# Gate and up projections of a SwiGLU layer by one level of Strassen products, with the down projection as a stage of its own

**Profile.** How to read it: one execution, slowest core, us unless ns; L and a number is a source line. 1 busy time by engine, 2 the same in 40 slices (tenths; PEclk the granted TensorE clock), 3 DMA queues, 4 the chain that set the end, 5 groups by cost and what they waited for, 6 DMA issues and landing times.

```text
span 2784.4 us, 34128 instructions
## 1 busy us (share of the span) xinstructions
PE 2762.0 (99%) x12553; PEld 2297.3 (83%) x12553; DVE 1313.0 (47%) x2343; ACT 951.6 (34%) x1604; POOL 3.2 (0%) x12
## 2 busy tenths in 40 slices
PE   8999999999999999999999999999999999999998
PEld 7888888888888888887888888888888888888886
DVE  3557775333333445567543434344444443444436
ACT  4334543323232333454432323223222222232323
POOL 0000000000000000000000000000000000000000
PEclk9999999999999999999999999999999999999999
DMA  4332223333333332333333333333333333333332
GB/s 160 97 92 76 76 76 91 96 94 98 98 98 95 94 128 98 98 121 99 106 99 99 98 91 97 98 98 90 99 97 98 98 96 94 97 98 98 97 93 90
DMA packets 137961, 272.61 MB, mean 98 GB/s; under 512 B 8908, under 2 KB 8996, under 8 KB 136996
## 3 DMA queue, kind: packets, MB, share of 16 engines
q1 hardware_dynamic: 137476, 268.55, 32.0%
q0 software_dynamic: 416, 3.15, 0.3%
HBM read 267.47 MB, written 4.19 MB: 98 GB/s over the span
## 4 chain that ended last, share of the span: by engine, by line
PE 97%; DVE 2%; ACT 0%; issue 0%; DMA 0%; DVEq 0%; ACTq 0%
PE bank L386 30%; PE bank L388 30%; PE bank L387 30%; PE bank L401 2%; PE bank L403 2%; PE bank L402 2%; PE bank L508 1%; PE bank L494 0%; DVE y_out L1462 0%; PE bank L624 0%; PE bank L596 0%; DVE h_lo L1032 0%; PE bank L482 0%; PE bank L481 0%; PE bank L438 0%
## 5 line engine op out<-in xcount | busy, mean ns | idle before, releaser
L1009 DVE SCALAR_TENSOR_TENSOR w_lo<-raw,par,w_hi 128x512 fp32r<-128x512 f32 x672 | 503.5, 751 | 904.3 <-ACT w_hi L702 903.1
L386 PE MATMUL bank<-h_hi,w_hi 128*128 128x512 f32 x2368 | 925.9, 391 | 0.0
L388 PE MATMUL bank<-h_hi,w_lo 128*128 128x512 f32 x2368 | 921.8, 389 | 0.0
L387 PE MATMUL bank<-h_lo,w_hi 128*128 128x512 f32 x2368 | 921.7, 389 | 0.0
L702 ACT ACTIVATE w_hi<-raw,par 128x512 fp32r<-128x512 f32 x672 | 486.7, 725 | 1095.7 <-PE bank L388 1007.2
L388 PEld LDWEIGHTS bank<-h_hi,w_lo 128*128 128x128 f32 x2368 | 444.4, 188 | 93.3
L386 PEld LDWEIGHTS bank<-h_hi,w_hi 128*128 128x128 f32 x2368 | 444.7, 188 | 90.2 <-issue 0.2
L387 PEld LDWEIGHTS bank<-h_lo,w_hi 128*128 128x128 f32 x2368 | 444.8, 188 | 89.8
L1007 DVE TENSOR_TENSOR w_lo<-raw,w_hi 128x512 fp32r<-128x512 f32 x320 | 221.3, 693 | 470.0 <-ACT w_hi L702 469.7
L702 ACT ACTIVATE w_hi<-raw 128x512 fp32r<-128x512 f32 x320 | 201.7, 631 | 551.5 <-PE bank L388 549.4
L386 PE MATMUL bank<-act_t,w_hi 128*128 128x512 f32 x704 | 274.0, 389 | 1.9 <-issue 1.6
(11 more groups left out here) (195 smaller groups left out, 2155.6 us busy)
## 6 DMA issues: line engine op xcount, KB each, us to landing
raw<-in_w_gate_up_dram SPq DMA_DIRECT2D x176, 512.0 KB, 3.7
raw<-in_w_in_dram SPq DMA_DIRECT2D x136, 512.0 KB, 3.7
raw<-in_w_down_dram SPq DMA_DIRECT2D x88, 512.0 KB, 3.6
raw<-in_w_out_dram SPq DMA_DIRECT2D x32, 512.0 KB, 3.6
raw<-in_w_conv_o_dram SPq DMA_DIRECT2D x16, 512.0 KB, 3.7
raw<-in_w_attn_o_dram SPq DMA_DIRECT2D x16, 512.0 KB, 3.6
raw<-in_w_xkv_dram SPq DMA_DIRECT2D x16, 512.0 KB, 3.5
x_nat<-in_x_dram SPq DMA_DIRECT2D x4, 1024.0 KB, 6.1
```

The source lines that it names most:

```text
L386: pe.matmul(o_, w_hi[:, s, c], hi, start=(k == 0), stop=False)
L387: pe.matmul(o_, w_hi[:, s, c], lo, start=False, stop=False)
L388: mm = pe.matmul(o_, w_lo[:, s, c], hi, start=False, stop=(k == n - 1))
L1009: nc.vector.scalar_tensor_tensor(w_lo[:, s, :], src, g[:, k:k + 1], w_hi[:, s, :], ALU.mult, ALU.subtract).then_inc(s_lo, 1)
```

**Timings so far.**

- median of 3 runs: 2786.31 us (2784.8 to 2786.5)
- profiled execution: 2786.28 us, span 2784.4 us
- PE busy: 2762.0 us, 99%
- PE weight loads busy: 2297.3 us, 83%
- VectorE (DVE) busy: 1313.0 us, 47%
- ScalarE (ACT) busy: 951.6 us, 34%
- the chain that ended last: PE 97%, DVE 2%
- DMA: 272.61 MB, mean 98 GB/s
- mean granted clock of TensorE: 0.997 of full speed

**Computes.**

```python
def rms_norm(x, g):
    xf = x.astype(jnp.float32)
    y = xf * lax.rsqrt(jnp.mean(xf * xf, axis=-1, keepdims=True) + EPS)
    return (y * g.astype(jnp.float32)).astype(x.dtype)

def swiglu(h, w_gate_up, w_down):
    gu = h @ w_gate_up
    g, u = gu[..., :D_FF], gu[..., D_FF:]
    return (jax.nn.silu(g) * u) @ w_down
...
        h = h + memory_cross_attention(rms_norm(h, g_xattn[l]), mem_n, w_xq[l], w_xkv[l], w_xo[l])
        h = h + swiglu(rms_norm(h, g_ffn[l]), w_gate_up[l], w_down[l])
    return rms_norm(h, g_final)
```

**Patch.** The gate and up weights of column tile 4 + b form a 2x2 block matrix: even and odd 128-row tiles of the contraction against gate and up. The input, with the norm's gain now multiplied in ahead, is split in the same way against the two halves of the positions. The product of the two is formed with seven products of half size (`P1`, `P2`, `P6`, `P7`, `Q5`, `P4`, `P3`), each of 8 tile pairs, three matmuls and 256 columns. Weight sums are formed in the raw buffers by VectorE, the input combinations `s1` to `s4` once. Four products accumulate in one PSUM region, of which ScalarE copies the state in between. The hidden tiles are stored to memory, the residual as well; both are loaded again for the down projection, which runs as 2 halves of the contraction by 4 groups of 22 blocks. The first four tile pairs are computed as before.

```diff
+def cycle_products(b):
+    more = b + 1 < BLOCKS
+    return [("P2", b), ("P6", b)] + [("P1", b + 1)] * more + [("P7", b)] + [("Q5", b + 1)] * more + [("P4", b), ("P3", b)]
...
+        braw = [at(f"braw{i}", (64, 96)[i] * KB, [P, 4, KP, P]) for i in range(2)]
...
+        def operand(name, kp):
+            if name in ("P1", "P2", "P4"):
+                kt, n = 2 * kp + (name != "P1"), slice(TH * (name == "P4"), TH * (name == "P4") + TH)
+                return h_hi[:, kt, n], h_lo[:, kt, n]
+            i = {"Q5": 0, "P6": 1, "P7": 2, "P3": 3}[name]
+            return s_hi_[i][:, kp, :], s_lo_[i][:, kp, :]
...
 # SyncE: the loads
+            def block_load(b, q):
+                if b == 0:
+                    sp.wait_ge(s_lo, B_U0 + 8 + 2 * q + 2)
+                elif b == 1:
...
+                else:
+                    sp.wait_ge(s_blo, NUMBER[("P7", "P4", "P3")[0 if q == 1 else 2 if q == 3 else 1], b - 2] + 2)
+                col = (4 + b) * P + FF * (q % 2)
+                sp.dma_start(braw[b % 2][:, q, :, :], halves[q // 2][:, :, col:col + P]).then_inc(s_braw[b % 2][q], 16)
...
+            def hidden_load(h):
+                n = place(h)
+                if h >= len(PLACES):
+                    sp.wait_ge(s_used, B_DOWN + 3 * HH + n + 1 - (G_DOWN + 3))
+                elif h < 4:
+                    sp.wait_ge(s_bused, NUMBER["Q5", BLOCKS - 1] + 2)
+                elif h < 8:
+                    sp.wait_ge(s_bused, NUMBER["P6", BLOCKS - 1] + 2)
+                elif h < 12:
+                    sp.wait_ge(s_bused, NUMBER["P7", BLOCKS - 1] + 2)
+                else:
+                    sp.wait_ge(s_bused, HALVES)
+                sp.wait_ge(s_hsp[h % 2], 16 * (h // 2 + 1))
+                sp.dma_start(PLACES[n].bitcast(F32), hid_dram[h]).then_inc(s_hld[n], 16)
...
+            for p in range(RAW):
...
+                sp.dma_start(raw[:, p, :, :], wd[256 * p:256 * p + 256, 0:512].rearrange("(b p) n -> p b n", p=P)).then_inc(s_raw[p], 16)
+            for h in range(len(PLACES)):
+                hidden_load(h)
+            for i in range(2):
+                sp.wait_ge(s_hsp[i], 16 * (HT // 2))
+            for c in range(4):
+                sp.dma_start(acc[:, 4 * c:4 * c + 4, :], acc_dram[c]).then_inc(s_ald[c], 16)
+            for hh in range(2):
+                for c in range(4):
+                    for p in range(HH // 2):
+                        if hh or c or p >= RAW:
+                            down_load(hh, c, p)
...
 # GpSimd: the stores
+            for c in range(4):
+                pool.wait_ge(s_hs, KT + 4 * c + 4)
+                pool.dma_start(acc_dram[c], acc[:, 4 * c:4 * c + 4, :]).then_inc(s_asp[c], 16)
+            for h in range(HT):
+                pool.wait_ge(s_alo, h + 1)
+                pool.dma_start(hid_dram[h], hid_t[:, h % 2, :, :].bitcast(F32)).then_inc(s_hsp[h % 2], 16)
...
 # TensorE
+            def product(name, b):
...
+                n, on = NUMBER[name, b], name in ("P6", "P7", "P4", "P3")
+                for half in range(2):
+                    pe.wait_ge(s_blo, n + half + 1)
+                    w_h, w_l = slot_hi[(n + half) % SLOTS], slot_lo[(n + half) % SLOTS]
+                    for q in range(4):
+                        u_h, u_l = operand(name, 4 * half + q)
+                        pe.matmul(r[:, 0:TH], w_h[:, q, :], u_h, start=(not on and half == 0 and q == 0), stop=False, skip_group_check=on)
+                        pe.matmul(r[:, 0:TH], w_h[:, q, :], u_l, start=False, stop=False, skip_group_check=on)
+                        mm = pe.matmul(r[:, 0:TH], w_l[:, q, :], u_h, start=False, stop=(half == 1 and q == 3), skip_group_check=on)
+                    mm.then_inc(s_bused, 1)
...
 # VectorE: one pair of column tiles
+            def sum_x1(b):
+                dve.wait_ge(s_braw[b % 2][1], 16 * (b // 2 + 1))
+                dve.wait_ge(s_blo, NUMBER["P1", b] + 2)
+                w = braw[b % 2]
+                nc.vector.tensor_tensor(w[:, 0, :, :], w[:, 0, :, :], w[:, 1, :, :], ALU.add).then_inc(s_x1, 1)
...
+            for b in range(BLOCKS):
+                for name, n in cycle_products(b):
+                    block_lo(name, n)
+                    if name == "P2":
+                        sum_x3(b)
+                        if b:
+                            gate_second(b - 1)
...
+                    if name == "P6":
+                        if b:
+                            up_first(b - 1)
+                        sum_x4(b)
+                        if b:
+                            up_scaled(b - 1)
+                    if name == "P1":
+                        if b:
+                            hidden_out(b - 1)
+                        sum_x1(n)
+                    if name == "P7":
...
+                        gate_first(b)
+                        if b:
+                            hidden_lo(3 + b)
+                    if name == "Q5":
+                        sum_x2(n)
+                    if name == "P4":
+                        up_second(b)
```

More of the change, by code:

```diff
@@ L46 @@
 FF = -(-8 * D // (3 * 256)) * 256
-FG = FF // 512
+HT = FF // P
+HH = HT // 2
 EPS = 1e-6
@@ L86 @@
 G_U0 = G_G0 + 1
-G_FFN = G_U0 + 1
-G_LAST = G_FFN + 6 * (FG - 1)
+G_DOWN = G_U0 + 1
+G_LAST = G_DOWN + 4
 RAW = 4
 SPL = 4
+KP = KT // 2
+TH = SEQ // 2
+BLOCKS = HT - 4
+SLOTS = 8
 XUNITS = XH * TT
@@ L99, in x_units, with product_counts @@
     return range(min(first[0], XUNITS), min(first[1], XUNITS)) if k >= 1 else range(0)
+def cycle_products(b):
+    more = b + 1 < BLOCKS
+    return [("P2", b), ("P6", b)] + [("P1", b + 1)] * more + [("P7", b)] + [("Q5", b + 1)] * more + [("P4", b), ("P3", b)]
+def product_counts():
+    order = [("P1", 0), ("Q5", 0)]
+    for b in range(BLOCKS):
+        order += cycle_products(b)
+    return {p: 2 * n for n, p in enumerate(order)}, 2 * len(order)
 def rope_table():
@@ L191, in build, with weights, place @@
         assert o <= size, o
+        snap = [[ssq[:, 0:TH], ssq[:, TH:SEQ], mask[:, :]], [snap1[:, i, :] for i in range(3)]]
+        odd_h = [v[:, :, :].rearrange("p (k e) n -> p e k n", e=2) for v in (h_hi, h_lo)]
+        slot_hi = [w_hi[:, i, :].rearrange("p (k n) -> p k n", k=4) for i in range(4)]
+        slot_lo = [w_lo[:, i, :].rearrange("p (k n) -> p k n", k=4) for i in range(4)]
+        for i in range(4):
+            ks, ns = slice(4 * (i // 2), 4 * (i // 2) + 4), slice(TH + P * (i % 2), TH + P * (i % 2) + P)
+            slot_hi.append(odd_h[0][:, 0, ks, ns])
+            slot_lo.append(odd_h[1][:, 0, ks, ns])
+        def operand(name, kp):
[4 more added lines that the diff above has]
+            return s_hi_[i][:, kp, :], s_lo_[i][:, kp, :]
+        def weights(name, b):
+            return braw[b % 2][:, {"P1": 0, "Q5": 0, "P6": 0, "P4": 0, "P7": 1, "P2": 2, "P3": 3}[name], :, :]
+        NUMBER, HALVES = product_counts()
+        SNAP_A, SNAP_B, SNAP_C = 0, 1, 2
+        PLACES = [s_res[:, i, :, :] for i in range(12)] + [h_both[:, :, k, :] for k in range(0, KT, 2)]
+        PLACES += [h_both[:, :, k, :] for k in range(1, KT, 2)] + [s_res[:, i, :, :] for i in (14, 15)]
+        def place(h):
+            return h if h < len(PLACES) else h - len(PLACES)
+        hid_dram = nc.dram_tensor("hidden_spilled", [HT, P, 2, SEQ], F32, kind="Internal").ap()
+        acc_dram = nc.dram_tensor("residual_spilled", [4, P, 4, SEQ], F32, kind="Internal").ap()
         bank = [ctx.enter_context(nc.psum_tensor(f"bank{i}", [P, 512], F32)) for i in range(8)]
@@ L264, in build @@
         s_xolo = sem("xheads_lo_ready")
+        s_u = sem("ffn_input_scaled")
+        s_sf = sem("combination_ready")
+        s_shi = sem("combination_hi_ready")
+        s_slo = sem("combination_lo_ready")
+        s_asp = [sem(f"residual_spilled{c}") for c in range(4)]
+        s_ald = [sem(f"residual_reloaded{c}") for c in range(4)]
+        s_braw = [[sem(f"block_raw_loaded{i}_{q}") for q in range(4)] for i in range(2)]
+        s_bhi = sem("block_weights_hi_ready")
+        s_blo = sem("block_weights_lo_ready")
+        s_bused = sem("block_weights_used")
+        s_x = s_x + [sem(f"weight_sum{i}_ready") for i in range(4)]
+        s_x1, s_x2, s_x3, s_x4 = s_x[TT:]
+        s_ca = sem("p1_copied")
+        s_cb = sem("p1_p6_copied")
+        s_cc = sem("p1_p6_p7_copied")
+        s_g1 = sem("gate_first_half_out")
+        s_g1n = sem("gate_first_half_scaled")
+        s_g2 = sem("gate_second_half_out")
+        s_u1 = sem("up_first_half_out")
+        s_u2 = sem("up_second_half_out")
+        s_un = sem("up_scaled")
+        s_silu = sem("silu_ready")
         s_upp = sem("hidden_ready")
@@ L267, in build @@
         s_alo = sem("hidden_lo_ready")
+        s_hsp = [sem(f"hidden_spilled{i}") for i in range(2)]
+        s_hld = [sem(f"hidden_loaded{i}") for i in range(len(PLACES))]
         s_fT = sem("final_transposed")
@@ L333, in _ @@
                 load(B_U0 // 2, 0, None, c, wgu, 256 * c, FF)
[L334 to L341, removed]
```

(284 more changed lines are left out.)

92 lines of the change are left out of this document (72 added, 20 removed).

**Predicted.** The prediction took TensorE to bound the kernel where the change acts, and summed 2786 - 70 (matmuls) + 17 (exit wait) + 8 (entry and last hidden tile) + 10 (small stalls) = 2751 us, range 2724 to 2805 us.

**After the run.** Faster: a run takes 1.1% less time than it did.

The kernel takes 2754.06 us (median of 4 runs, 2752.59 to 2755.26) against 2785.56 us for the kernel before on the same chip: a ratio of 0.9887, with a 95% interval of 0.987 to 0.9904. That is 31.5 us, or 1.1%, faster. The profiled execution has a span of 2750.8 us, 33.6 us under that of before.

A forecast was written before the change was run, and what follows sets the result against it.

The forecast's parts named there:

- The gain of the matmuls: Gate and up products: 168 matmuls of 256 columns take 20.0 us per pair, not 21.7; 40 pairs save about 70 us.
- the busy weight loads: 256-column matmuls: at 118.9 ns, with weight loads busy all the time, each costs more than half of a wide one.
- TensorE stays the bound in the cycles: Product cycles: TensorE expected to stay ahead at 20.0 us per pair, VectorE having about 17 us of real work.
- the 10 us set aside for small stalls: Product cycles: small stalls were expected to cost some 10 us in all.
- the in-order waits leave little slack: VectorE in the product cycles: about 17 us real work of 20.0 us per pair, with in-order waits leaving little slack.
- Exit and entry, put at 25 us: Both ends of the products: 17 us idle at the exit, and about 8 us for entry and last hidden tile.
- The new wait: Exit: down weights from k = 8 queue behind about 13.6 MB, 34 us at some 400 GB/s; TensorE idles some 17 us.
- The entry and the start of the down projection, put at 8 us: Start and end of the products: entry and the last hidden tile cost about 8 us together.
- The rival: Cycle bound by VectorE's chain or 512-byte-row loads: about 23 us, kernel about 2870 us; slower by over 0.2%: chance 0.20.

**Why the prediction was right: 2751 us against 2754 us, with three terms that were off and cancelled.**

**The main cause.** The kernel is 31.5 us faster because the seven half-size products need less of TensorE than the plain four: 6720 matmuls of 256 columns at 120.1 ns instead of 3840 of 512 columns at 226.7 ns, 64 us less. With the plain products put back and the rest of the rearrangement kept, the kernel took 2807.8 us: 54 us more than with the half-size products, and 23 us more than the kernel before. Of the difference between 64 and 54 us, 8 us are the entry and the copies, which the plain products don't pay; the other 2 us were not traced.

**The gain of the matmuls, put at 70 us, was 64 us.** The step took the cost of a 256-column matmul, 118.9 ns, from the count of a 22 us window; over the products it is 120.1 ns, and 1.2 ns times 6720 matmuls is 8 us, of which 1 us comes back as the wide matmul's cost was read 0.3 ns too low. The matmuls were not slower in the products: from start to start they are 120.0 ns apart in that window too, but its 185 count those cut by its edges, too coarse for a number that is multiplied so often. The step was right in that each half-width matmul costs more than half of a wide one, but not in taking the busy weight loads for the reason: with 192 columns a matmul cost 111.6 ns, so at 256 columns the loads do not yet set the cost. One product in eight saved would be 109 us of 870.5 us; 45 us of that go because about 13 ns of each matmul do not shrink with its columns, at 256 as at 512. The Trainium skill, page "TensorE: Matmul & The Clock Gate", section "Back-to-back issue gap", puts the gap of isolated warm matmuls at columns / 2.4 + 2.5 ns, by an estimate 109 and 216 ns here; the traces show 120 and 227 ns, each with its weight load, and the measurement decides.

**TensorE stays the bound in the cycles: right, and the 10 us set aside for small stalls were 1 us.** For the cycle of seven products on one pair of column tiles the prediction gave VectorE about 17 us of 20.0 us, and feared that the in-order waits leave little slack. VectorE was busy for 336.5 of 400 us, 16.9 us of 20.1 us; TensorE had no idle time in these 400 us and two waits of 0.5 us in all forty cycles. With 192 columns per matmul, a cycle of 168 * 111.6 ns = 18.7 us, VectorE was busy for 90% and TensorE still did not wait for it, so the slack is at least 1.4 us per cycle.

**Exit and entry, put at 25 us, were about 34 us.** The new wait was named right: the down weights for the ninth hidden tile (k = 8) and later stand behind the hidden tiles and the residual. Its size was put at 17 us, and it was 20.2 us. The estimate had the 13.6 MB ahead of the weights take 34 us and some preparation after the last product; the weights landed 45 us after it. From 2226 to 2268 us the DMA engines moved 16.9 MB, at about the 400 GB/s that was assumed. Beside the 13.6 MB these held 1.6 MB that no term counted, the last hidden tile's store and the gain of the final norm, and the rest was the end of hidden tiles issued before and the beginning of the weights themselves. The entry and the start of the down projection, put at 8 us, took 7 and 3 us, and the clock (below) 3.6 us at the exit. With the weights issued between the hidden tiles the kernel took 2729.6 us, 24.4 us less, and with only the residual moved behind them 2744.7 us, 9.3 us less. The Trainium skill, page "DMA: Bandwidth & Descriptors", section "Where 436 GB/s comes from", puts the ceiling of the fabric at 435 GB/s and one core's share of HBM at about 358 GB/s, and has the latter bind for loads from HBM. The 403 GB/s measured over 42 us lie between the two, and the measurement decides.

What no term held is the half clock. After each of the three gaps of the changed kernel the granted clock is 0.50, the lower level of 1.2 GHz, for the next matmuls (us, busy time and instructions of each engine, granted clock, DMA share, GB/s):

```profile
1419.80:1425.00 5.20, 5.16 (x24) 5.19 (x25) 5.17 (x7) 3.75 (x7) 1.07 (x2) 0.50 0.37 145
2227.40:2230.50 3.10, 3.07 (x7) 2.49 (x8) 2.07 (x4) 0.00 (x0) 0.53 (x1) 0.50 1.03 403
2271.00:2274.80 3.80, 3.80 (x9) 3.02 (x10) 1.84 (x3) 1.10 (x2) 0.00 (x0) 0.50 0.66 230
```

TensorE was idle for 4.7, 3.0 and 20.0 us ahead of them, and 2.4, 1.6 and 2.0 us were lost by matmuls 0.21 us instead of 0.12 us and 0.43 us instead of 0.23 us apart: 6.0 us (at the exit ten matmuls took 3.9 and 4.3 us instead of 2.3 us). A gap of 3.0 us is not always followed by this: in the kernel with the weights between the hidden tiles the same gap was followed by a granted clock of 1.00, and why is not shown. So that order gave 24.4 us and not 20 us: both slow stretches of the exit, 3.6 us, go with it.

The entry wait of 4.7 us is VectorE's backlog. Its steps in order of time (start, us, idle before):

```profile
1410.90 1.22 DVE L1749 TENSOR_TENSOR braw<-braw 128x1024 f32<-128x1024 f32 x1
1412.04 0.68 DVE L1725 TENSOR_TENSOR up_t<-bank,rbc 128x512 f32<-128x512 f32 x1
...
1418.40 0.69 DVE L1727 TENSOR_TENSOR up_t<-up_t,tile 128x512 f32<-128x512 f32 x1
1419.01 1.28 DVE L1734 TENSOR_TENSOR h_lo<-braw,h_hi 128x512 fp32r<-128x512 f32 x2
```

From 1412.0 to 1419.0 us it evicts the four plain tiles; only then comes the residual of the third product's weights, for which TensorE had been waiting since 1414.9 us. This is read from the trace; another order at the entry was not tried.

**The rival, a cycle of 23 us bound by VectorE's chain or by block loads in 512-byte rows, did not come.** The loads moved 512 KB in 4.7 us instead of 3.7 us. The DMA engines' share rose from 0.33 to 0.44 in the cycles, while they moved 130 GB/s instead of 96, so the share for the same bytes stayed as it was, with four times as many packets per byte in the block loads.

The sum as predicted was -70 + 17 + 8 + 10 = -35 us, and as measured about -64 + 27 + 7 + 1 = -29 us, with 2 us more for the pauses that only the kernel before had: -31 us, against 31.5 us between the medians. The gain was overstated by 6 us and the exit and entry were understated by 9 us, and the 9 us of overstated stalls made up for most of that. That the total came within 3 us is luck in part and no proof of each term.

**What to carry to other kernels.**

A level of Strassen products pays on TensorE only by what the smaller matmuls leave of the eighth: price the half-width matmul from a long stretch of the same kind, since here 45 of 109 us went into a part of each matmul that doesn't shrink. When a stage ends by loading much back, the first weights of the next stage belong between those loads, in the order of use; here that order alone is worth 24 us, beside 31.5 us for the whole change. Count the bytes still in flight when the stage ends as well as those issued after it.

**What the runs showed of the hardware that was not expected.**

- A 192-column matmul in float32r, with a weight load of its own, costs 111.6 ns, against 119.9 ns with 256 columns and 226.5 ns with 512. Matmuls of 128 columns with a weight load each start 0.11 us apart too, but one whose weights had been loaded behind a wide matmul took 0.06 us. Below about 240 columns (where 13.2 ns plus the columns at 2.4 GHz come to 111.6 ns; an estimate from the first three) a narrower matmul brings nothing more as long as each has a weight load of its own. The Trainium skill, page "TensorE: Matmul & The Clock Gate", section "LDWEIGHTS (loading the stationary operand)", puts a weight load at columns / 1.2 ns, by an estimate 107 ns for 128 columns; the floor measured here is 5 ns above it.
- Loads in 512-byte rows took 4.7 us for 512 KB, against 3.7 us in 2 KB rows, while more bytes were moved in all (130 against 96 GB/s).
- Sixteen issues of hidden tiles took 20.98 us of SyncE's queue while the DMA engines were full, 1.3 us each. Yet the bytes set the wait and not the issues: with four issues of 4.2 MB, which had taken 3.1 us of the queue, put behind the weights, the wait fell by 9.5 us.
- An idle gap of 3.0 us was followed by 3 us at half clock in the changed kernel and by full clock in the kernel with the weights between the hidden tiles.
